# Experts' weights stored in memory in the order of their SBUF slot, loaded by two transfers with a semaphore each

### What is the reference?

```python
def expert_block(args):
    xb, e = args
    return (jax.nn.silu(xb @ w_gate[e]) * (xb @ w_up[e])) @ w_down[e]

y_rows = lax.map(expert_block, (x_rows, blk_e)).reshape(P, Dm)
y = jax.ops.segment_sum(y_rows * row_w[:, None], row_tok, num_segments=T + 1)[:T]
```

### Which lines change?

The host joins each expert's three matrices into one array `w_exp[e]` of 128 rows by 6144 floats. Row p is what partition p of a slot holds: for each of the eight k the 256 floats of gate and the 256 of up, and then the two 1024-float rows of down. A load is now two transfers: one of 16 KB in each partition (gate and up, 2 MB) and one of 8 KB in each partition (down, 1 MB). Each has its own semaphore for the slot. The gate/up product waits for the first alone, and the down product for the second. What is computed is unchanged, and so is the number of bytes.

```diff
 def load_expert(eng, m, io, e, slot):
-    eng.dma_start(m.gateup[slot][:, :, 0:FF], io["w_gate"][e].rearrange("(p k) f -> p k f", p=P)
-            ).then_inc(m.w_sem[slot], 16)
-    eng.dma_start(m.gateup[slot][:, :, FF:2 * FF], io["w_up"][e].rearrange("(p k) f -> p k f", p=P)
-            ).then_inc(m.w_sem[slot], 16)
-    eng.dma_start(m.down[slot], io["w_down"][e].rearrange("(k p) d -> p k d", p=P)).then_inc(m.w_sem[slot], 16)
+    n = KT * 2 * FF
+    eng.dma_start(m.slots[slot][:, 0:n], io["w_exp"][e][:, 0:n]).then_inc(m.w_sem[slot], 16)
+    eng.dma_start(m.slots[slot][:, n:], io["w_exp"][e][:, n:]).then_inc(m.down_sem[slot], 16)
...
                 def down(b, k):
                     pe.wait_ge(s["hT"], 4 * b + k + 1)
+                    pe.wait_ge(m.down_sem[k], 16 * b + 16)
                     pe.wait_ge(s["y"], 4 * b + k)
...
-                        pe.wait_ge(m.w_sem[k], 48 * b + 48)
+                        pe.wait_ge(m.w_sem[k], 16 * b + 16)
...
+        m.slots = [slot(k) for k in range(SLOTS)]
...
-        "w_gate": a["exp_w_gate"][0], "w_up": a["exp_w_up"][0], "w_down": a["exp_w_down"][0],
+        "w_exp": np.concatenate([
+            np.concatenate([a[n][0].reshape(NE, P, KT, FF) for n in ("exp_w_gate", "exp_w_up")],
+                           axis=3).reshape(NE, P, -1),
+            a["exp_w_down"][0].reshape(NE, 2, P, D).transpose(0, 2, 1, 3).reshape(NE, P, -1)], axis=2),
```

More of the change, by code:

```diff
@@ L1918, in build @@
         m.w_out_in = sem("w_out_in")
-        m.w_sem = [sem(f"w_sem{k}") for k in range(SLOTS)]
+        m.w_sem, m.down_sem = [[sem(f"{n}_sem{k}") for k in range(SLOTS)] for n in ("w", "down")]
         def const(name):
```

### What did one profiled run look like?

How to read it: one execution, slowest core, us unless ns; L and a number is a source line. 1 busy time by engine, 2 the same in 40 slices (tenths; PEclk the granted TensorE clock), 3 DMA queues, 4 the chain that set the end, 5 groups by cost and what they waited for, 6 DMA issues and landing times. The chain is left out here.

```text
span 1582.0 us, 17197 instructions
## 1 busy us (share of the span) xinstructions
PE 1410.8 (89%) x6114; PEld 867.9 (55%) x6134; DVE 569.8 (36%) x1161; ACT 382.7 (24%) x942; POOL 281.8 (18%) x433
## 2 busy tenths in 40 slices
PE   6999999999865699999995889999719999999996
PEld 3554555555544587888874455566514444444442
DVE  1323432244263357654553122344561221221221
ACT  1111111121115444544442022333201111111110
POOL 1121211122110021110000000000032333333331
PEclk9999999999987679999997999999759999999998
DMA  9311100112086210100001201120244999999992
GB/s 366 109 39 54 53 27 27 53 40 63 4 300 233 74 41 28 34 22 27 15 7 63 88 27 53 54 75 33 105 149 141 333 326 327 332 329 329 330 330 74
DMA packets 127396, 202.32 MB, mean 128 GB/s; under 512 B 12896, under 2 KB 88800, under 8 KB 127200
## 3 DMA queue, kind: packets, MB, share of 16 engines
q1 hardware_dynamic: 111776, 171.49, 31.7%
q0 software_dynamic: 13968, 25.20, 4.3%
q10 hardware_dynamic: 1584, 4.72, 0.9%
HBM read 193.50 MB, written 33.55 MB: 144 GB/s over the span
## 5 line engine op out<-in xcount | busy, mean ns | idle before, releaser
L462 PE MATMUL pj<-arena,xT 128*128 128x512 f32 (+1 forms) x768 | 316.7, 566 | 11.9 <-POOL xT L344 6.6
L1790 PE MATMUL egu<-arena,exT 128*128 128x512 f32 x512 | 228.9, 600 | 9.3 <-DMA arena<-in_w_down 7.8
L462 PEld LDWEIGHTS pj<-arena,xT 128*128 128x128 f32 x768 | 143.7, 192 | 154.3 <-issue 143.0
L1790 PEld LDWEIGHTS egu<-arena,exT 128*128 128x128 f32 x512 | 95.8, 192 | 121.2 <-issue 118.0
L1137 DVE TENSOR_REDUCE anm<-asc 128x1 f32<-128x640 f32 (+7 forms) x128 | 90.5, 707 | 122.2 <-PE asc L1041 121.4
L1098 ACT ACTIVATE ap<-asc,anm 128x640 f32<-128x640 f32 (+7 forms) x128 | 89.8, 701 | 157.8 <-DVE anm L1137 147.5
L1778 PE MATMUL eyp<-arena,ehT 128*128 128x512 f32 x256 | 115.3, 593 | 1.4 <-DVE ey L1862 1.4
L1300 PE MATMUL xpj<-arena,xTA 128*128 128x512 f32 x256 | 113.3, 601 | 0.7 <-ACT xTA L1367 0.7
L244 ACT ACTIVATE raw<-pj,xr 128x512 f32<-128x512 f32 (+1 forms) x48 | 31.4, 655 | 293.2 <-PE pj L462 293.2
L1052 PE MATMUL atp<-early,ap 128*128 128x128 f32 x528 | 83.3, 282 | 5.1 <-ACT apT L1109 4.4
L1846 DVE TENSOR_TENSOR eh<-esg,egu 128x256 f32<-128x256 f32 x32 | 13.5, 421 | 206.2 <-ACT esg L1830 206.2
(11 more groups left out here) (338 smaller groups left out, 1986.9 us busy)
## 6 DMA issues: line engine op xcount, KB each, us to landing
arena<-in_w_gate SPq DMA_DIRECT2D x32, 1024.0 KB, 10.9
arena<-in_w_up SPq DMA_DIRECT2D x32, 1024.0 KB, 15.0
arena<-in_w_down SPq DMA_DIRECT2D x32, 1024.0 KB, 15.7
arena<-in_w_in SPq DMA_DIRECT2D x5, 2048.0 KB, 19.3
x<-in_x ACTq DMA_DIRECT2D x8, 512.0 KB, 3.6
rope<-in_rope SPq DMA_DIRECT2D x8, 512.0 KB, 4.5
arena<-in_w_out SPq DMA_DIRECT2D x1, 4096.0 KB, 16.3
aq<-q_d SPq DMA_DIRECT2D x32, 128.0 KB, 3.1
```

Of the source, the lines that this page charges most:

```text
L462: last = nc.tensor.matmul(dst[:, 0:n], xT[i % 2][:, k, :], w[c][:, k, :], start=k == 0, stop=k == KT - 1)
L1790: last = nc.tensor.matmul(gu[k % 2][:], xT[k % 2][:, c, :], m.gateup[k][:, c, :], start=c == 0, stop=c == KT - 1)
```

### What were the times without the change?

| what | value |
|---|---|
| median of 3 runs | 1586.3 us (1585.95 to 1587.65) |
| the profiled execution's own time | 1583.93 us |
| its span | 1582.0 us |
| TensorE matmul busy over the span | 1410.8 us (89%) |
| experts' gate/up products (L1790) | 512 matmuls, 228.9 us busy |
| experts' down products (L1778) | 256 matmuls, 115.3 us busy |
| experts' item phase | from about 1198 us to the end |
| SyncE's queue over the span | 111776 packets, 171.49 MB, 31.7% of 16 engines |
| packets under 2 KB, of 127396 | 88800 |
| mean granted TensorE clock | 0.938 |

### Did it help?

The edit saved 1.1% of the run time.

| | before | after |
|---|---|---|
| median of 9 runs each | 1586.3 us (1584.33 to 1594.51) | 1570.74 us (1567.65 to 1580.44) |
| ratio, 95% interval | | 0.9889 [0.9867, 0.9911] |
| profiled execution, own time and span | 1583.93 and 1582.0 us | 1567.65 and 1565.7 us |
| TensorE matmul busy over the span | 1410.8 us | 1406.0 us |
| SyncE's queue: packets, share of 16 engines | 111776, 31.7% | 45728, 29.4% |

The kernel became 1.1% faster. In the two profiled executions the span is 16.3 us shorter. At 1140 us, where the last prefetch is issued, the two traces are 0.1 us apart or less (in between they had drifted by up to 0.7 us and come back), so everything was won behind that.

What follows compares the result with a forecast made beforehand. The prediction took TensorE to set the pace where the change acts, with transfers just behind. Winning nearly all of the 7.8 us of waits gave 1586.3 - 7.5 = 1578.8 us, predicted as 1579 us, between 1576 and 1584 us.

Steps and rivals of the forecast that it cites:

- the waits of the items sum to 7.8 us, so that is what there is to win there: TensorE's 11 waits for expert transfers, from 1320 us on: nearly all of their 7.8 us should go, nothing replacing them.
- 2 KB rows reached 388 GB/s at the start of the kernel and TensorE asks for about 340, so the pauses end: Expert weight loads: without 1 KB rows, some 350 to 380 GB/s expected, against about 340 for an unbroken TensorE.
- the separate semaphore shortens each wait, and alone it would be worth some 3 us: Expert items: gate/up starts a third of a load earlier; with no rise in rate, a gain of some 3 us.
- the phases ahead only receive the same four prefetches, so nothing is won there: Phases ahead of the experts: they only receive the same four prefetches; no gain was counted there.
- long rows may hold back GpSimd's transfers and cost time: Expert items: 16 KB rows delay GpSimd's gathers and read-backs, say 0.3 us in each of 28; about 1590 us; slower: 0.05.

### Why the prediction missed

The prediction gave 1579 us, between 1576 and 1584, and the kernel took 1570.74 us. The direction was right, the gain of 7.5 us was half of the 15.6 us measured. Two terms were off: the pauses between items were worth more than the sum of the listed waits, and the stretch ahead of the items was put at nothing. The profiled spans differ by 16.3 us, and they say where it went.

**Main cause of the measured outcome.** Of the 16.4 us that the trace accounts for, 10.7 us are pauses of TensorE between items, in which it waited for an expert's weights. The new layout of the weights ended them: from the second gate/up product to the last, 30 items, the kernel took 352.70 us before and 341.97 us after, and 341.97 us too with the new layout and a single semaphore. Another 4.5 us came from SyncE, which handed over two loads in 4.1 us in place of 13.9 and so let the routing phase start earlier. The last 1.2 us are a first gate/up product that ran shorter, which is not shown to be the change's doing.

Why the weights came late: one half of the DMA engines had more to do than the other, as far as the runs show. An item has 64 token rows in the mean, and they fill the lower half of the 128 partitions. With the old layout, and only the token rows dealt over all 128 partitions, the pauses vanished: 341.98 us for the same 30 items. The DMA view from 1340 to 1372 us (share in tenths and GB/s in 40 slices of 0.8 us), before and then after, falls from about 400 GB/s to 200 to 230 GB/s at times, with and without pauses of TensorE:

```profile
DMA  9998999999985969997899999978899988999999
GB/s 317 402 388 233 344 389 394 405 412 387 390 316 204 223 205 385 413 397 234 315 388 389 380 388 383 397 288 218 306 397 401 332 207 276 385 377 337 393 387 417
```

```profile
DMA  5579799999899754697999999899755969999979
GB/s 205 210 246 384 317 420 471 410 389 405 353 420 410 267 210 200 215 343 312 425 389 492 410 364 389 358 430 282 307 200 210 389 251 435 389 451 430 369 297 456
```

In the packet records from 1340 to 1480 us exactly 8 packets are under way for 4% of the time before, 9% with gate and up in 2 KB rows and 14% after, and for 1% or less in both kernels with the rows dealt out; 7 packets are so for 2% or less everywhere. That speaks for two halves of 8 engines. It also shows that idle engines of the lighter half cost nothing by themselves: the kernel after has most of it and no pause.

The packet records of the traces from about 1320 to 1500 us give a median of 46 ns for a 1 KB packet, 84 for 2 KB, 159 for 4 KB, 309 for 8 KB and 611 for 16 KB, which is about 8 ns for each packet and 38 ns for each KB. From these medians follows an estimate of what an engine has to do in one item, which takes 11.40 us without a pause; it assumes that the 192 token packets of 4 KB that an item has in the mean are shared among 8 engines (24 each) or, with the rows dealt out, among 16 (12 each):

```
kernel                          weights of one expert          token rows     sum      pauses
before                          128 x 46 + 16 x 159 = 8.4 us   24 x 159       12.2 us  10.7 us
gate/up in 2 KB rows             64 x 84 + 16 x 159 = 7.9 us   24 x 159       11.7 us  11.7 us
the change                        8 x 611 + 8 x 309 = 7.4 us   24 x 159       11.2 us  none
before, rows dealt out                                8.4 us   12 x 159       10.3 us  none
2 KB rows, rows dealt out                             7.9 us   12 x 159        9.8 us  none
```

By these medians, pauses came in just the kernels whose sum lies over 11.40 us. The sum is no more than a rough guide. It doesn't rank the pauses (2 KB rows had no fewer than the kernel before), and it leans on the choice of the median: with the mean times of the same records (49 to 53, 92 to 100, 159 to 195, 311 and 694 ns) the five sums are 13.2, 12.6, 11.9, 11.2 and 10.9 us. The order holds, but the kernel after then lies over 11.40 us as well, without a pause. So it is shown that the new layout ends the pauses, and that dealing out the rows does; that the new layout does it by taking some 1.1 us (by the medians) off the share of each engine is an estimate. That a half of the engines is meant, and which packets they carry, is inferred from the drops to half the rate, from the 8 packets and from what dealing out the rows did; the records don't name the engine. The Trainium skill, "DMA: Bandwidth & Descriptors", section "The descriptor swizzle", says that in a transfer to 128 partitions engines 0 to 7 write partitions 0 to 63 and engines 8 to 15 the rest. The runs fit that as far as halves go: stretches of 200 to 230 GB/s and 8 packets with the rows in the lower partitions, and with the old layout a mean share of 0.99 to 1.00 with no pause once they were dealt out. Which engines they are, no run shows.

**Step: the waits of the items sum to 7.8 us, so that is what there is to win there. Mis-sized.** The pauses did go altogether. But measured from start to start they cost 10.7 us. A wait listed with 1.27 us made its item 1.43 us longer, and over its 11 waits the list fell short by 2.9 us. The ends of matmuls are modelled in the profile, which may be the reason; that is not shown.

**Step: 2 KB rows reached 388 GB/s at the start of the kernel and TensorE asks for about 340, so the pauses end. Failed as an argument.** With gate and up in rows of 2 KB the items took 353.6 us from the second to the last, no better than before, and the DMA share was 0.89 to 0.91 with pauses. A rate shown elsewhere did not settle it: with the same 2 KB rows and the token rows dealt out the items took 341.97 us. Nor did the rate rise to the 350 to 380 GB/s that were expected; it was 341 to 348 GB/s after, which is what an unbroken TensorE takes. That the pauses went altogether was luck as far as this argument goes: 2 KB rows would not have done it, the rows of 8 and 16 KB did.

**Step: the separate semaphore shortens each wait, and alone it would be worth some 3 us. Near in size, wrong in kind.** Alone it won 2.1 us of the items, once, by putting off the first pause by four items; the pauses behind it came as before. The kernel took 1587.16 us with it, ratio 0.9991 [0.996, 1.0022], so that no gain shows in the time. Beside the new layout the semaphore changed nothing in the trace (span 1565.8 us without it, 1565.7 with it).

**Step: the phases ahead only receive the same four prefetches, so nothing is won there. Failed, and it left out 4.5 us.** All engines wait for each other between two phases. At the end of the cross-attention SyncE hands over the loads of slots 2 and 3. With 2304 rows per expert this took it 13.9 us, with 256 rows 4.1 us. SyncE was the last engine to arrive at the meeting of the phases, so routing began 4.8 us late, of which 4.5 us reached the first gate/up product. With the new form used for these two loads alone the kernel took 1579.36 us, ratio 0.9953 [0.9927, 0.9979], and VectorE's wait ahead of routing fell from 5.34 to 0.54 us, while the pauses of the items stayed (353.3 us). The first item's product also ran 1.2 us shorter, with the clock back at full speed sooner after it had begun. That isn't shown to be the change's doing: with the old layout it took 9.85 us in one kernel and 8.49 us in another, where only the token rows were dealt out. The profile before had shown the wait at the meeting: VectorE idle for 5.3 us ahead of the routing phase, and SyncE's queue busy until 1154.8 us. The prediction looked at waits from 1200 us on alone. The Trainium skill, "Perfetto Trace Analysis", section "What 'DMA-bound' means", calls the window of such an instruction on the issuing engine "descriptor generation, not data movement". The trace agrees: SyncE was through with 6 MB in 4.1 us, and the two 2 MB transfers among them took 12.3 us in the median to land.

**Step: long rows may hold back GpSimd's transfers and cost time. Only its first half happened.** The gathers' median to landing rose from 7.8 to 9.5 us (from 1320 to 1560 us before, to 1500 us after). TensorE had no pause for them after the change, so it cost nothing.

### What carries over to other kernels?

A mean DMA share of 95% or 90% does not say whether transfers limit: look at a window of one item in slices. A plateau at one half suggests that some engines have more to do than the rest. By itself it is no loss (the kernel after has it without a pause), but where another engine waits for transfers it says where to look. Where a gather fills only part of the partitions, deal its rows over all of them; here that one table gave the items as much as the new layout (342.0 us). And an engine that only issues transfers still has to reach the meeting of the phases: many short rows handed over just ahead of it delay every other engine. Read what a pause costs from start to start of the repeated work, not from the list of waits. The new layout and the dealt rows were not run together; with no pause left in either, an estimate is that only the 4.5 us ahead of the items would add to the dealt rows.

### What did the runs show of the hardware?

- A packet's median time grew almost straight with its size, 46, 84, 159, 309 and 611 ns for 1, 2, 4, 8 and 16 KB. The mean of the 16 KB packets was higher, 694 ns.
- A mean share of 0.99 to 1.00 over 160 us at 342 to 348 GB/s went without a pause of TensorE (1 and 4 KB packets, token rows dealt over all partitions), while another kernel paused at a share of 0.89 and 325 GB/s (2 and 4 KB packets, token rows in the lower partitions).
- SyncE needed 13.9 us to hand over two experts in 2304 rows each, 10.5 us in 1280 rows each (rows of 2 KB and 4 KB), and 4.1 us in 256 rows each. Its instruction time is not a constant per transfer: in the kernel before a down transfer took 1.12 us to hand over in the first refill and 7.17 us five refills later.
